# A streaming encoder step: one step moved behind the recurrent state update, one weight load moved, attention units grouped in turns

**Trace summary.** How to read it: one execution, slowest core, us unless ns; L and a number is a source line. 1 busy time by engine, 2 the same in 40 slices (tenths; PEclk the granted TensorE clock), 3 DMA queues, 4 the chain that set the end, 5 groups by cost and what they waited for, 6 DMA issues and landing times.

```text
span 2071.5 us, 37260 instructions
## 1 busy us (share of the span) xinstructions
PE 1958.1 (95%) x15616; PEld 1846.7 (89%) x15616; DVE 1013.8 (49%) x1820; ACT 760.6 (37%) x1332; POOL 166.6 (8%) x167
## 2 busy tenths in 40 slices
PE   4999888999998899999999999998999999999996
PEld 4999777787876899999999999996679999999996
DVE  7835367667763457332233245175755633233334
ACT  5844345444543134221122233235853322112221
POOL 0000233122230000000000000003310000000000
PEclk9999989899998899999999999999999999999998
DMA  4111000000001222212221122336521221221121
GB/s 174 62 61 50 10 2 15 15 15 15 14 14 54 98 82 64 79 67 77 82 82 61 60 88 83 119 116 251 191 102 62 82 72 56 77 102 62 67 64 64
DMA packets 30325, 150.70 MB, mean 73 GB/s; under 512 B 4784, under 2 KB 7600, under 8 KB 17872
## 3 DMA queue, kind: packets, MB, share of 16 engines
q1 hardware_dynamic: 30160, 148.32, 20.6%
HBM read 137.84 MB, written 10.47 MB: 72 GB/s over the span
## 4 chain that ended last, share of the span: by engine, by line
PE 85%; DVE 8%; issue 3%; ACT 2%; DMA 1%; SPq 0%; POOL 0%; DVEq 0%; ACTq 0%; POOLq 0%
PE ps L654 20%; PE ps L656 20%; PE ps L655 20%; PE ps L1472 3%; PE ps L746 2%; PE ps L748 2%; PE ps L747 2%; PE ps L1457 1%; DVE gram L1956 1%; PE ps L1434 1%; PE ps L2152 1%; PE ps L1390 1%; PE ps L2172 1%; PE ps L1503 1%; PE ps L1396 1%
## 5 line engine op out<-in xcount | busy, mean ns | idle before, releaser
L654 PE MATMUL ps<-x_hi,w_hi 128*128 128x320 f32 x2192 | 682.9, 312 | 25.2 <-DVE x_lo L804 16.1
L656 PE MATMUL ps<-x_hi,w_lo 128*128 128x320 f32 x2192 | 679.9, 310 | 0.0
L655 PE MATMUL ps<-x_lo,w_hi 128*128 128x320 f32 x2064 | 638.9, 310 | 0.0
L649 DVE TENSOR_TENSOR w_lo<-raw,w_hi 128x2048 fp32r<-128x2048 f32 (+3 forms) x109 | 227.4, 2086 | 484.7 <-ACT w_hi L642 484.6
L654 PEld LDWEIGHTS ps<-x_hi,w_hi 128*128 128x128 f32 x2192 | 415.1, 189 | 28.5 <-issue 23.8
L656 PEld LDWEIGHTS ps<-x_hi,w_lo 128*128 128x128 f32 x2192 | 415.0, 189 | 0.0
L655 PEld LDWEIGHTS ps<-x_lo,w_hi 128*128 128x128 f32 x2064 | 389.7, 189 | 0.2
L642 ACT ACTIVATE w_hi<-raw 128x2048 fp32r<-128x2048 f32 (+3 forms) x109 | 190.0, 1744 | 504.6 <-PE ps L656 499.5
L654 PE MATMUL ps<-hid_hi,w_hi 128*128 128x320 f32 x704 | 217.4, 309 | 0.0
L655 PE MATMUL ps<-hid_lo,w_hi 128*128 128x320 f32 x704 | 217.4, 309 | 0.0
L656 PE MATMUL ps<-hid_hi,w_lo 128*128 128x320 f32 x704 | 217.4, 309 | 0.0
(11 more groups left out here) (265 smaller groups left out, 2833.1 us busy)
## 6 DMA issues: line engine op xcount, KB each, us to landing
raw<-in_w_gate SPq DMA_DIRECT2D x22, 1024.0 KB, 4.8
raw<-in_w_up SPq DMA_DIRECT2D x22, 1024.0 KB, 4.8
raw<-in_w_down SPq DMA_DIRECT2D x16, 768.0 KB, 4.3
raw<-in_w_down SPq DMA_DIRECT2D x16, 640.0 KB, 3.9
raw<-in_w_kv SPq DMA_DIRECT2D x8, 1024.0 KB, 4.8
past_k<-in_past_k SPq DMA_DIRECT2D x8, 1024.0 KB, 7.0
past_v<-in_past_v SPq DMA_DIRECT2D x8, 1024.0 KB, 4.9
raw<-in_w_r SPq DMA_DIRECT2D x4, 1024.0 KB, 6.9
```

The costliest lines, as they stand in the source:

```text
L649: dve.tensor_tensor(w_lo[:, slot, 0:n], raw[:, slot, 0:n], w_hi[:, slot, 0:n].bitcast(F32), SUB) \
L654: pe.matmul(out, w, x, start=start, stop=False)
L655: pe.matmul(out, w, xl, start=False, stop=False)
L656: return pe.matmul(out, wl, x, start=False, stop=stop)
```

**Starting point.**

| what | before |
|---|---|
| median of 3 runs (lowest to highest) | 2075.43 us (2066.83 to 2082.31) |
| the profiled execution's own time / its span | 2073.25 us / 2071.5 us |
| TensorE matmuls busy | 1958.1 us (95%) |
| VectorE, ScalarE, GpSimd busy | 1013.8, 760.6, 166.6 us |
| TensorE on the chain that ended last | 85% |
| last inverse, 652 to 674 us: TensorE busy of 22 us | 12.03 us, granted clock 0.83 |
| attention, 1409 to 1529 us: TensorE, VectorE, ScalarE busy of 120 us | 108.10, 82.50, 94.39 us |
| attention, 1469 to 1484 us alone: TensorE, ScalarE busy of 15 us | 14.54, 12.13 us |
| TensorE waits for the state update (line 2043), 240 to 640 us | 6.7 us in 4 waits |
| TensorE waits for copied probabilities (line 2219) in attention | 2.9 us in 3 waits |

**Computes.**

```python
# time mix, for each head
S = S * w + (S @ a) b^T + v k^T          # one step of the state
y = S @ r
yn = (y - mean) * rsqrt(var + GN_EPS)    # scaling of the outputs
out = ((yn * lnx_g + lnx_b + bonus) * g) @ w_o
# forgetting attention, for each head
s = q @ k^T * SCALE + cq - ck            # ck: running sum of log forget values
p = softmax(where(k_pos <= q_pos, s, -inf))
o = p @ v
h = h + o @ w_ob
```

**Change tried.** There are three parts. In the rounds, the scaling of the outputs (`dve_normed`) at slot 8 stands behind the state update of that slot on VectorE. In the last inverse, the first chunk of w_o is loaded ahead of the store of the previous tile's state, after the last `u` of that tile, and ScalarE makes its high part at slot 17, behind that slot's inverse work and its part of x_hi, where before it was at slot 16. In attention the 48 units form 32 turns, (p3), (p2), (s0, s1), (p1, p0) for each of the eight; a turn's scores are made in one turn, its probabilities transposed two turns later and its product made three turns later (before: three and four units later), with the product now ahead of the transposition on TensorE. The two sample units of a turn share PSUM banks. The diff, cut:

```diff
--- before.py
+++ after.py
@@ -516,12 +516,14 @@
     for c in range(C_Q, C_Q + 4):
         lin_plan(c)
 
-    KINDS = {0: "ppspsp", NF - 1: "spsppp"}
-    UNITS = []
+    TURN_KINDS = [(("p", 3),), (("p", 2),), (("s", 0), ("s", 1)), (("p", 1), ("p", 0))]
+    LAST_KINDS = [TURN_KINDS[2], TURN_KINDS[0], TURN_KINDS[1], TURN_KINDS[3]]
+    UNITS, TURNS = [], []
     for g in range(NF):
-        left = {"p": iter(range(NPT - 1, -1, -1)), "s": iter(range(2))}
-        UNITS += [(kind, g, next(left[kind])) for kind in KINDS.get(g, "pspspp")]
-    NU = len(UNITS)
+        for kinds in LAST_KINDS if g == NF - 1 else TURN_KINDS:
+            TURNS.append(range(len(UNITS), len(UNITS) + len(kinds)))
+            UNITS += [(kind, g, n) for kind, n in kinds]
+    NU, NTURNS = len(UNITS), len(TURNS)
     unit = {u: i for i, u in enumerate(UNITS)}
     LAST_SAMPLE = unit["s", NS - 1, 1]
 
...
-        if o_t_at(i) is not None:
-            take(("o_t", o_t_at(i)), 3)
+        return (4, 2) if kind == "p" and n >= 2 else (4 + n, 1)
+
+    for j in range(NTURNS + 5):
+        for i in turn(j):
+            if score_col(i):
+                take_beside(("score", i), ("score", i - 1))
+            else:
+                take(("score", i), j % 2 * 2 + (UNITS[i][2] if is_sample(i) else 0), 1 if is_sample(i) else 2)
+        for i in turn(j - 3):
+            if is_sample(i) and UNITS[i][2]:
+                take_beside(out_key(i), out_key(i - 1))
+            elif out_key(i) not in place:
+                take(out_key(i), 7 if is_sample(i) else 6)
+        for i in turn(j - 2):
+            take(("prob", i), *prob_banks(i))
+        for i in o_t_of(j - 4):
+            if UNITS[i][2]:
+                take_beside(("o_t", i), ("o_t", i - 1))
+            else:
+                take(("o_t", i), 7)
     for c in range(C_OB, C_OB + 4):
         lin_plan(c)
     ffn_plan(1)
@@ -1608,11 +1636,11 @@
                 act_prepare(act, i + 1, k, chain)
             if tile_of(i - 2) and k == 16:
                 act_scaled(act, i - 2)
-            if i == NF - 1 and k == SLOTS - 4:
+            if i == NF - 1 and k >= SLOTS - 5:
+                act_x_hi(act, "o", k - (SLOTS - 5), r_t[:, k - (SLOTS - 5), :], emptied_at("zg", k - (SLOTS - 5)))
+            if i == NF - 1 and k == SLOTS - 3:
                 filled(act, ("s_state", NF - 2, 1))
                 make_hi(act, C_O)
-            if i == NF - 1 and k >= SLOTS - 5:
-                act_x_hi(act, "o", k - (SLOTS - 5), r_t[:, k - (SLOTS - 5), :], emptied_at("zg", k - (SLOTS - 5)))
             if tile_of(i + 2) and k == SLOTS - 1:
                 act.preload_act_table_set("exp_and_others")
             if tile_of(i + 1) and k == SLOTS - 1:
@@ -1851,10 +1879,10 @@
                     dve_centre(dve, i - 2, chain)
                 elif k == 3:
                     dve_variance(dve, i - 2)
-                elif k == 8:
-                    dve_normed(dve, i - 2)
             if tile_of(i - 1):
                 dve_states(dve, i - 1, k, chain)
+            if tile_of(i - 2) and k == 8:
+                dve_normed(dve, i - 2)
             if tile_of(i - 2) and k == 12:
                 dve_bonus(dve, i - 2)
             if tile_of(i + 1):
@@ -2110,19 +2138,18 @@
         pe_pair(pe, ("f",), C_F, P, "kv")
         for c in range(C_Q, C_Q + 4):
             pe_features(pe, c, "q")
-        for i in range(NU + 6):
-            if i < NU:
+        for j in range(NTURNS + 5):
+            for i in turn(j):
                 pe_scores(pe, i)
-            if 3 <= i < NU + 3:
-                pe_prob_t(pe, i - 3)
-            if 4 <= i < NU + 4:
-                pe_out(pe, i - 4)
-            j = o_t_at(i)
-            if j is not None:
-                key = ("o_t", j)
-                emptied(pe, out_key(j))
+            for i in turn(j - 3):
+                pe_out(pe, i)
+            for i in turn(j - 2):
+                pe_prob_t(pe, i)
+            for i in o_t_of(j - 4):
+                key, n = ("o_t", i), UNITS[i][2]
+                emptied(pe, out_key(i))
                 bank = claim(pe, key)
-                fill(pe.transpose(ps[:, bank, 0:P], o_tok[:, UNITS[j][2], :], ident), key)
+                fill(pe.transpose(ps[:, bank, (2 + n) * P:(3 + n) * P], o_tok[:, n, :], ident), key)
 
     def pe_scores(pe, i):
         kind, a, n = UNITS[i]
...
@@ -2135,10 +2162,11 @@
                     f = 4 * n + f4
                     mm = pe.matmul(ps[32 * f4:32 * f4 + 32, bank, keys], q_stream[:, a, f, :], of[:, f, :], start=True, stop=True)
         else:
+            at = slice(score_col(i), score_col(i) + (n + 1) * P)
             keys = (n + 1) * P
             for hh in range(2):
                 rows = slice(hh * HD, (hh + 1) * HD)
-                mm = pe.matmul(ps[:, bank + hh, 0:keys], query_t[rows, a, n * P:(n + 1) * P], key_t[rows, a, 0:keys], start=True, stop=True)
+                mm = pe.matmul(ps[:, bank + hh, at], query_t[rows, a, n * P:(n + 1) * P], key_t[rows, a, 0:keys], start=True, stop=True)
         fill(mm, ("score", i))
 
     def pe_prob_t(pe, i):
...
@@ -2206,46 +2234,47 @@
                 act.activation(log_e[:, :], log_e[:, :], ACT.Exp, scale=-1.0).then_inc(S("f_exp_made"), 1)
                 act.wait_ge(S("f_u_made"), 1)
                 act.activation(log_l[:, :], log_u[:, :], ACT.Ln).then_inc(S("f_ln_made"), 1)
-        for i in range(NU + 6):
-            if 3 <= i < NU + 3:
-                j = i - 3
-                n, key = unit_keys(j), ("prob", j)
+        for j in range(NTURNS + 5):
+            for i in turn(j - 3):
+                kind, a, n = UNITS[i]
+                if kind == "s":
+                    key = out_key(i)
+                    bank = filled(act, key)
+                    if n == 0:
+                        filled(act, out_key(i + 1))
+                    act.wait_ge(S("prob_made"), i + 1)
+                    read(act.activation(o_tok[:, n, :], ps[:, bank, n * P:(n + 1) * P], ACT.Copy, scale=row_inv[:, i % 6, 0:1]), key)
+                elif n == 0:
+                    key = out_key(i)
+                    bank = filled(act, key)
+                    read(act.activation(query_t[:, a, 0:TP], ps[:, bank, :], ACT.Copy), key)
+            for i in turn(j - 2):
+                n, key = unit_keys(i), ("prob", i)
                 bank = filled(act, key)
-                if j >= 2:
-                    act.wait_ge(*out_done(j - 2))
-                heads = 1 if is_sample(j) else 2
-                made = ps[:, bank:bank + heads, 0:n] if prob_banks(j)[1] == 2 else \
+                if i >= 2:
+                    act.wait_ge(*out_done(i - 2))
+                heads = 1 if is_sample(i) else 2
+                made = ps[:, bank:bank + heads, 0:n] if prob_banks(i)[1] == 2 else \
                     ps[:, bank, 0:heads * n].rearrange("p (h n) -> p h n", h=heads)
-                read(act.activation(prob_t[:, j % 2, 0:heads, 0:n], made, ACT.Copy), key)
-            if i < NU:
+                read(act.activation(prob_t[:, i % 2, 0:heads, 0:n], made, ACT.Copy), key)
+            for i in turn(j):
                 n = unit_keys(i)
                 emptied(act, ("score", i))
                 for hh in range(1 if is_sample(i) else 2):
                     ins = act.activation(probs[i % 4][:, hh, 0:n], probs[i % 4][:, hh, 0:n], ACT.Exp, scale=-1.0,
                                          bias=low[:, i % 4, hh:hh + 1], accum_out=row_sum[:, i % 4, hh:hh + 1])
                 ins.then_inc(S("exp_made"), 1)
-            if i == 14:
+            if j == 9:
                 make_hi(act, C_OB)
-            j = i - 4
-            if 0 <= j < NU:
-                kind, a, n = UNITS[j]
-                if kind == "s":
-                    key = out_key(j)
-                    bank = filled(act, key)
-                    act.wait_ge(S("prob_made"), j + 1)
-                    read(act.activation(o_tok[:, n, :], ps[:, bank, 0:P], ACT.Copy, scale=row_inv[:, j % 6, 0:1]), key)
-                elif n == 0:
-                    key = out_key(j)
-                    bank = filled(act, key)
-                    read(act.activation(query_t[:, a, 0:TP], ps[:, bank, :], ACT.Copy), key)
-            j = o_t_at(i)
-            if j is not None:
-                _, s, half = UNITS[j]
-                key = ("o_t", j)
+            for i in o_t_of(j - 4):
+                _, s, half = UNITS[i]
+                key = ("o_t", i)
                 bank = filled(act, key)
+                if half == 0:
+                    filled(act, ("o_t", i + 1))
                 for pp in range(2):
                     rows = slice(pp * HD, (pp + 1) * HD)
-                    v = ps[rows, bank, 0:P].rearrange("p (f c) -> p f c", f=4)[:, :, pp * TS:(pp + 1) * TS]
+                    v = ps[rows, bank, (2 + half) * P:(3 + half) * P].rearrange("p (f c) -> p f c", f=4)[:, :, pp * TS:(pp + 1) * TS]
```

(84 more changed lines are left out.)

**Predicted.** The prediction took TensorE to bound the kernel, busy 95% of the span; its terms, 6.5 + 2 + 3 = 11.5 us, led from 2075.4 to 2064 us, with a range of 2053 to 2077 us.

**Effect.** New time over old: 0.9891, so faster.

| | before | after |
|---|---|---|
| median of 4 runs (lowest to highest) | 2075.04 us (2066.83 to 2082.31) | 2052.28 us (2047.28 to 2057.30) |
| ratio, 95% interval | | 0.9891, 0.9846 to 0.9937 |
| the profiled execution's own time / its span | 2073.25 / 2071.5 us | 2057.3 / 2055.5 us |
| TensorE matmuls busy | 1958.1 us | 1945.6 us |

The kernel became faster by 22.8 us in these runs.

A forecast was written before the change was run, and what follows sets the result against it.

The forecast's parts named there:

- 3 us net for attention: Attention: 7 x 8 x 0.10 = 5.6 us from fewer changes of kind on TensorE, less some new waits; 3 us net off.
- 6.5 us for the last inverse: Last inverse: an earlier w_o load and later high part remove most of TensorE's 6.82 us idle; 6.5 us off.
- the load is issued some 3 us earlier ... by then the chunk should be there: Last inverse: w_o's first chunk, loaded some 3 us earlier, should have landed when ScalarE makes its high part.
- 2 us for the scaling: Slot 8: at most 0.82 us off each of four state-update waits summing to 6.7 us, a little returned; 2 us off.
- The strongest way to lose: Attention: TensorE waits about 1 us for copied probabilities in each of 32 turns, losing 32 us; kernel about 2093 us.

**Why the prediction was too small.**

The forecast was 2064 us, 11.5 us less; measured were 22.8 us in the first runs and 19.1 us (ratio 0.9902, interval 0.9885 to 0.9920) in a larger set, 23 runs of the kernel before and 6 after. The direction held, and so did the mechanism of the two larger terms; they were sized too low, the one for attention most.

**The main cause** of the gain, 9.1 of the 19.1 us, is one wait of TensorE in the last inverse, the last round in which a triangular matrix is inverted. There ScalarE waited 5.05 us for the first chunk of the output weights w_o and spent 1.91 us on its high part, ahead of the copy that TensorE needed, and TensorE idled 6.82 us. With the load moved earlier and the high part moved behind that copy, and nothing else changed, the kernel took 2062.74 us against 2071.8, and the stretch from the last copy of u before it to the first matmul of w_o that uses a low part took 16.50 us in place of 24.60. With the high part moved alone, the load left late, the kernel took 2064.4 us against 2070.82 and that stretch took 16.50 us too: the order on ScalarE is enough to remove the wait. The earlier load alone was not run. An estimate from the traces says that it would have removed most of the wait as well: placed where the change has it, it would have been issued at 649.55 us in the kernel before and, at the 4.9 us that it took after the change, landed at 654.45, where ScalarE began to wait for it at 654.29. The second cause is attention, 111.0 us in place of 117.5 with the turns alone (2065.45 us against 2071.8).

**The term "3 us net for attention"** failed most: 6.4 us. It was 5.6 us for 56 fewer changes of kind on TensorE at 0.10 us each, less 2.6 for new waits. TensorE's busy time fell by 8.2 us, and its idle time rose by 2.0. The price was near: eight matmuls advance in 0.22 us before others that use the same part of TensorE's array and in 0.33 before others that do not, so 0.11. The count was a little low, since what costs is the change of that part and not of the kind of work, and such changes fall from 155 to 94, by 61: the transposition of the sample outputs, which uses 128*128, now stands behind another that does. That makes about 6.7 us; where the other 1.5 us of busy time went was not found. The Trainium skill has a rule that fits (TensorEngine Tiling (Array Packing), Key Properties): changing the tiling mode of the array, not just the tile, drains TensorE. It gives no figure there; this trace agrees with the rule, and gives the 0.11 us.

**The term "6.5 us for the last inverse"** was near: the stretch gained 8.10. It took off the wait and not what the wait did to the clock. After the idle time TensorE's granted clock stood at 0.57 (mean of 5 us, between the levels 1.2 and 2.4 GHz), and five matmuls took 1.27 us that take 0.71 without it. TensorE's busy time in the stretch went from 14.68 to 12.81 us with the two moves alone. The step "the load is issued some 3 us earlier ... by then the chunk should be there" came true; with the high part behind TensorE's copy it was not needed.

**The term "2 us for the scaling"**, for moving the scaling of the outputs behind the state update that TensorE waits for, is not settled. The longest wait fell from 2.26 to 1.53 us as forecast, but with the scaling moved alone TensorE's four such waits fell only from 6.7 to 6.1 us, and with the whole change they sum to 7.7 us in one trace and 6.1 in another. The scaling moved alone measured 3.6 us less, interval 1 to 8. The rounds differ by as much from one execution to the next with nothing changed in them: from 250 us to the start of the last inverse they took 393.2, 399.5, 399.6 and 401.1 us in four kernels that leave them as before, and 387.3, 394.0, 395.0 and 397.4 us in four with the scaling moved. So that part of the gain is measured but not explained.

**The strongest way to lose**, about 1 us of waiting for copied probabilities in each of 32 turns, did not come: these waits went from 2.9 to 3.5 us. It was a real risk all the same: with TensorE alternating between the units of a turn, all else as in the change, attention took 134.6 us, with 26.5 us idle.

**The range** (2053 to 2077 us) ended just above the measured 2052.28. With the attention term at 6.4 and the inverse term at 8.1 the same sum is 16.5 us, or 2058.9 us, inside it. Of the other 6.6 us, 3.6 are the start of the sum: 2075.43 us was the median of three runs of the kernel before, and 23 runs of it gave 2071.8. The remaining 3 us lie in the rounds, with the scaling and their scatter. That the first runs show a gain of over 1% (0.9891), which had a chance of 0.15, is in part luck of those few runs: the larger set has 0.9902.

**What to carry to other kernels.**

Look at what an in-order engine waits for just before it serves the busiest engine: a 1.91 us preparation for later work, waiting 5.05 us on its DMA, cost 8 us because it stood one slot too early for a load that came late. Moving the preparation was enough here. When TensorE is full, count how often its program changes the part of the array in use, and read the price from a block followed by the same part against the same block followed by another. Removing an idle stretch gives back more than the stretch if the granted clock had fallen in it. Before adding up terms of a few us, take enough runs of the kernel before: here three runs put its median 3.6 us off that of 23.

**What the runs showed that was not expected.**

The rounds before the last inverse do not take the same time twice, and their time goes with TensorE's granted clock, which falls to half (1.2 of 2.4 GHz) at places that differ between executions. Two kernels with the same rounds, in stretches of 5 us (columns: window and length, busy time and count of TensorE, its weight loads, VectorE, ScalarE and GpSimd, TensorE's granted clock, DMA share, GB/s); the kernel before:

```profile
260.00:265.00 5.00, 3.73 (x49) 2.67 (x47) 4.98 (x9) 1.70 (x5) 4.77 (x4) 1.00 0.00 0
265.00:270.00 5.00, 3.74 (x27) 3.32 (x27) 2.72 (x8) 2.72 (x5) 1.90 (x2) 0.70 0.00 0
270.00:275.00 5.00, 4.94 (x31) 4.00 (x31) 0.99 (x3) 2.09 (x6) 1.96 (x2) 0.50 0.00 0
275.00:280.00 5.00, 5.00 (x28) 3.73 (x28) 1.71 (x5) 1.80 (x5) 0.00 (x0) 0.50 0.01 3
```

and the one with attention in turns alone:

```profile
255.00:260.00 5.00, 3.14 (x39) 2.08 (x35) 3.36 (x8) 4.33 (x8) 2.61 (x2) 0.98 0.01 3
260.00:265.00 5.00, 5.00 (x29) 3.81 (x27) 3.86 (x9) 1.33 (x4) 4.76 (x4) 0.50 0.00 0
265.00:270.00 5.00, 4.87 (x55) 4.12 (x54) 3.42 (x8) 3.51 (x9) 1.91 (x2) 0.84 0.00 0
270.00:275.00 5.00, 4.61 (x46) 2.92 (x44) 2.51 (x8) 3.08 (x8) 1.87 (x2) 1.00 0.00 0
275.00:280.00 5.00, 4.74 (x62) 3.44 (x62) 3.29 (x8) 0.51 (x2) 0.00 (x0) 1.00 0.02 3
```

In both TensorE had been only partly busy before the clock fell (3.73 of 5 us in the first; 3.14 of 5 us from 255 to 260 in the second). In the first it stays at 0.50 through two stretches in which TensorE is busy 4.94 and 5.00 of 5 us; in the second it is back at 1.00 by then. In eight traces the rounds (250 us to the start of the last inverse) took from 387 us, at a mean granted clock of 0.95, to 401 us, at 0.90, while attention repeated to 0.3 us in kernels that share its order (117.4 to 117.5 us, and 111.0 to 111.3).
